# Layer 0's scores: one product of 128 rows and 256 columns for two heads' halves, with zeros in the keys' other rows

## The chip, the cores and the metric

The kernel runs on one core of a Trainium2 chip (trn2). The metric is the device time of one execution in microseconds (us). The engines are TensorE (PE in the profile, with its weight loads as PEld), VectorE (DVE), ScalarE (ACT), GpSimd (POOL) and SyncE (SP), which issues nearly all DMAs.

## What is computed

A trunk of two layers on one sequence of 512 tokens, width 1024. Layer 0 is a sliding attention over chunks of 64 tokens with sinks (16 query heads, 4 key heads of width 64), layer 1 a differential attention; a convolutional feed-forward block stands behind each. Cut to what matters here, layer 0's attention is:

```python
q, k, v = jnp.split(h @ w_in, [1024, 1280], axis=-1)          # 16, 4 and 4 heads of 64
q, k = apply_partial_rope(q, cos, sin), apply_partial_rope(k, cos, sin)
kb, vb = band(k), band(v)                                      # own chunk and the one before
sc = einsum('bcqhgd,bckhd->bchgqk', qc, kb) * HEAD_DIM ** -0.5
sc = where(valid, sc, NEG_INF)                                 # chunk 0 has no chunk before it
p = softmax(concatenate([sc, sink], -1))[..., :-1]
o = einsum('bchgqk,bckhd->bcqhgd', p, vb) @ w_out
```

The kernel keeps single precision by splitting each operand in a rounded high part (`_hi`) and the rest (`_lo`), and by three products for each one: low by high, high by low, high by high.

## The kernel before

Layer 0's attention runs in four units `u` (`UA = 4`), one for each key head. A unit has 256 query columns (four heads), 64 key and 64 value columns, for all 512 tokens in four tiles `t` of 128 tokens. The queries are transposed into `qt_hi`/`qt_lo`, planes 0 and 1: heads 0 and 1 of a plane stand in rows 0 to 63 and 64 to 127 (`e = 0, 1`). Plane 2 holds the unit's keys, in both halves of the rows. A fill of a plane is four transposes on TensorE (`fill_qk`, matmuls of line 653), a copy on ScalarE (`high_qk`, line 1151) and a subtraction on VectorE (`low_qk`, line 1524); fill 2 is the keys'.

`scores_a(u, t)` (line 709) makes the scores of tile t: for each of its two chunks `j`, three products for `e = 0` and three for `e = 1`, alternating, each with 64 rows and 128 columns, into two banks, one for each `e`. In tile 0 a small product of a mask (line 715) takes away the chunk before the first. After it `maxima_a` (line 1546, VectorE), `exps_a` (line 1173, ScalarE, four activations) and `divide_a` (line 1559, VectorE) make the probabilities `prob`, `probs_a` transposes them (line 653, TensorE), `high_p` and `low_p` split them, and `values_a` (lines 542 to 544, into bank `OBK`) makes the outputs, which `high_out_a` (line 1260) and `low_out_a` (line 1695) take out.

The order of all this is written out by hand. In `unit_a(u)` TensorE's small steps are interleaved with slabs of four matmuls of the next units' projection (line 612), or in units 2 and 3 with slabs of three matmuls of the output projection (`out_ahead`); the tuple `n` says how many slabs stand between which steps. The order within unit u is: probs 0, values 0, scores 2, probs 1, values 1, scores 3, fill 0 of unit u+1, probs 2, fills 1 and 2, values 2, scores 0 of unit u+1, probs 3, values 3, scores 1 of unit u+1. ScalarE and VectorE work through their own lists in the same manner, strictly in order: `take` and `low_v` carry projections out, `rope` (line 1505) turns queries and keys once all four tiles are taken, `weights` splits the next weights (lines 1093 and 1457). Each step waits on counting semaphores. `scores_a(u, 0)` waits on `tlo_done` for fill 2, that is, for the keys' low part. In unit 2 the fills 0 and 2 of unit 3 use the same bank, so fill 2 waits for `low_qk` of fill 0.

The few lines that the change turns on are these of `scores_a`:

```python
for m, (a, b) in enumerate(((qt_lo, qt_hi), (qt_hi, qt_lo), (qt_hi, qt_hi))):
    for e in range(2):
        rows = slice(e * HD, (e + 1) * HD)
        ins = pe.matmul(ps[:, s_bank(t) + e, j * P:(j + 1) * P], head_queries(a)[rows, g, :, :],
                        keys_of(b, rows, t, j), start=(m == 0), ...)
```

## Time and profile before

| | |
|---|---|
| median of three runs | 1159.88 us (1158.69 to 1160.02) |
| profiled execution | 1161.6 us, of which the span from the first to the last instruction is 1159.8 us |
| TensorE matmuls busy | 1142.5 us, 99% |
| VectorE, ScalarE, GpSimd busy | 692.2 us (60%), 463.4 us (40%), 3.0 us |
| layer 0's attention, from the first fill to the last values | about 36 to 150 us |
| granted TensorE clock | 0.998 of full |

The duration that the profile gives a matmul is its latency; the pace of a stream of matmuls is read from the distance of their starts. In a timeline, `x2` says that two instructions of one form are merged in the row, and what stands in brackets is the idle time before and what ended it. `64*128 64x128` is a matmul with 64 rows of the array, 128 stationary and 128 streamed columns.

### The profile page before, as it was taken

What the parts mean: (1) busy time and instruction counts of PE and PEld (TensorE: products, weight loads), DVE (VectorE), ACT (ScalarE), POOL (GpSimd) and SP (SyncE); (2) the same over time, 40 slices, a digit from 0 to 9 for tenths busy, and PEclk for the clock granted to TensorE, in tenths of its full rate; (3) what the DMA queues carried; (4) which work ended last, traced back from release to release, by engine and by line L of the source; (5) the groups of instructions that cost most, each with busy time, mean ns of one, the idle gap of its engine ahead of it and who ended that gap; (6) DMA issues with size and microseconds to landing.
All of it is one profiled execution on the core that took longest, in us unless ns stands there. A gap on an engine that the chain in (4) does not pass through costs nothing.

```text
span 1159.8 us, 16141 instructions
## 1 busy us (share of the span) xinstructions
PE 1142.5 (99%) x5796; PEld 970.3 (84%) x5796; DVE 692.2 (60%) x1169; ACT 463.4 (40%) x939; POOL 3.0 (0%) x28
## 2 busy tenths in 40 slices
PE   9999999999999999999999999999999999999997
PEld 9989788888888878888999889787888888888886
DVE  6788856556556553338677777846655655643334
ACT  6777644212212222326555565634221221223324
POOL 1000000000000000000000000000000000000000
PEclk9999999999999999999999999999999999999999
DMA  6311023332333223225122111023333332213222
GB/s 219 81 55 56 28 84 109 109 92 89 109 91 90 72 73 106 93 90 164 55 76 89 56 54 55 1 88 114 107 109 89 92 109 88 74 58 105 90 96 104
DMA packets 144524, 101.96 MB, mean 88 GB/s; under 512 B 12041, under 2 KB 137190, under 8 KB 144486
## 3 DMA queue, kind: packets, MB, share of 16 engines
q1 hardware_dynamic: 144462, 101.45, 28.2%
q8 instruction: 24, 0.39, 0.1%
q14 instruction: 14, 0.11, 0.0%
q10 hardware_dynamic: 24, 0.01, 0.0%
HBM read 99.34 MB, written 2.10 MB: 87 GB/s over the span
## 4 chain that ended last, share of the span: by engine, by line
PE 89%; DVE 7%; ACT 2%; issue 1%; DMA 0%; DVEq 0%; ACTq 0%
PE ps L542 22%; PE ps L544 22%; PE ps L543 22%; PE ps L612 15%; PE ps L653 2%; DVE w_lo L1457 2%; PE ps L801 2%; PE ps L827 1%; PE ps L878 1%; ACT prob L1173 1%; DVE den L1546 1%; DVE ot_lo L1695 1%; ACT w_hi L1093 0%; DVE h_lo L1488 0%; PE ps L552 0%
## 5 line engine op out<-in xcount | busy, mean ns | idle before, releaser
L1093 ACT ACTIVATE w_hi<-raw 128x512 fp32r<-128x512 f32 (+2 forms) x204 | 191.7, 970 | 294.9 <-PE ps L544 294.5
L542 PE MATMUL ps<-h_hi,w_lo 128*128 128x512 f32 x704 | 274.8, 390 | 1.3 <-DVE w_lo L1457 1.3
L544 PE MATMUL ps<-h_hi,w_hi 128*128 128x512 f32 x704 | 273.9, 389 | 0.0
L543 PE MATMUL ps<-h_lo,w_hi 128*128 128x512 f32 x704 | 273.9, 389 | 0.0
L1457 DVE TENSOR_TENSOR w_lo<-raw,w_hi 128x512 fp32r<-128x512 f32 (+2 forms) x204 | 222.5, 1113 | 8.8 <-ACT w_hi L1093 8.7
L542 PEld LDWEIGHTS ps<-h_hi,w_lo 128*128 128x128 f32 x704 | 132.1, 188 | 29.4 <-DVE w_lo L1457 1.7
L543 PEld LDWEIGHTS ps<-h_lo,w_hi 128*128 128x128 f32 x704 | 132.1, 188 | 28.0 <-issue 0.5
L544 PEld LDWEIGHTS ps<-h_hi,w_hi 128*128 128x128 f32 x704 | 132.1, 188 | 27.4
L1793 DVE TENSOR_TENSOR normed<-ps,rstd 128x512 f32<-128x512 f32 x44 | 30.4, 692 | 170.1 <-PE ps L544 161.6
L612 PE MATMUL ps<-w_hi,h_lo 128*128 128x384 f32 x368 | 126.2, 343 | 0.5 <-DVE w_lo L1457 0.5
L612 PE MATMUL ps<-w_hi,h_hi 128*128 128x384 f32 x368 | 126.1, 343 | 0.0
L612 PE MATMUL ps<-w_lo,h_hi 128*128 128x384 f32 x368 | 125.5, 341 | 0.0
L1784 DVE TENSOR_TENSOR u_lo<-u_all,u_hi 128x512 fp32r<-128x512 f32 x44 | 30.4, 692 | 139.9 <-ACT u_hi L1319 139.9
L1319 ACT ACTIVATE u_hi<-u_all 128x512 fp32r (+1 forms) x44 | 27.7, 631 | 149.6 <-PE ps L544 149.6
L612 PEld LDWEIGHTS ps<-w_hi,h_lo 128*128 128x128 f32 x368 | 69.2, 188 | 4.3 <-issue 1.7
L612 PEld LDWEIGHTS ps<-w_lo,h_hi 128*128 128x128 f32 x368 | 69.2, 188 | 0.7
L612 PEld LDWEIGHTS ps<-w_hi,h_hi 128*128 128x128 f32 x368 | 69.2, 188 | 0.4
L542 PE MATMUL ps<-u_hi,w_lo 128*128 128x512 f32 x176 | 68.7, 390 | 0.6 <-DVE u_all L1802 0.3
L542 PE MATMUL ps<-w_hi,u_lo 128*128 128x512 f32 x176 | 68.8, 391 | 0.2 <-DVE w_lo L1457 0.2
L544 PE MATMUL ps<-w_hi,u_hi 128*128 128x512 f32 x176 | 68.5, 389 | 0.0
L543 PE MATMUL ps<-w_lo,u_hi 128*128 128x512 f32 x176 | 68.5, 389 | 0.0
L544 PE MATMUL ps<-u_hi,w_hi 128*128 128x512 f32 x176 | 68.5, 389 | 0.0
(199 smaller groups left out, 1610.7 us busy)
## 6 DMA issues: line engine op xcount, KB each, us to landing
raw<-in_ffn_w_up SPq DMA_DIRECT2D x88, 512.0 KB, 4.5
raw<-in_ffn_w_down SPq DMA_DIRECT2D x44, 512.0 KB, 3.3
raw<-in_b_w_in SPq DMA_DIRECT2D x24, 512.0 KB, 4.8
raw<-in_a_w_in SPq DMA_DIRECT2D x3, 1024.0 KB, 7.3
raw<-in_a_w_out SPq DMA_DIRECT2D x2, 1536.0 KB, 7.2
raw<-in_b_w_out SPq DMA_DIRECT2D x2, 1536.0 KB, 6.4
x_tok<-in_x SPq DMA_DIRECT2D x4, 512.0 KB, 4.3
out<-x_tok SPq DMA_DIRECT2D x8, 256.0 KB, 2.0
```

What stands on the lines that cost most here:

```text
L542: pe.matmul(out_, a_lo, b_hi, start=start, stop=False)
L543: pe.matmul(out_, a_hi, b_lo, start=False, stop=False)
L544: return pe.matmul(out_, a_hi, b_hi, start=False, stop=stop)
L612: ins = pe.matmul(ps[:, pj(u, t), 0:UW], a[:, kc, tok], b[:, kc, :], start=(kc == 0 and m == 0), stop=(kc == KC - 1 and m == 2))
L653: ins = pe.transpose(ps[:, bank, c * P:(c + 1) * P], i, ident[:, :])
L801: pe.matmul(ps[:, s_bank(t) + e, 0:n], a[rows, 0, q], b[rows, 1, 0:n], start=(m == 0), stop=False)
L827: ins = pe.matmul(both, v[:, s, k, :], pt[:, :, k * P:(k + 1) * P], start=(i == 0), stop=(i == len(passes) - 1))
L1093: act.activation(w_hi[:, s, at], raw[:, s, at], ACT.Copy).then_inc(hi_done, 1)
L1319: act.activation(u_hi[:, s, :], u_all[:, bass.ds(f, 1), :], ACT.Copy).then_inc(uhi_done, 1)
L1457: dve.tensor_tensor(w_lo[:, s, at], raw[:, s, at], w_hi[:, s, at].bitcast(F32), ALU.subtract).then_inc(lo_done, 1)
L1784: dve.tensor_tensor(u_lo[:, s, :], u_all[:, bass.ds(f, 1), :].rearrange("p a b -> p (a b)"), u_hi[:, s, :].bitcast(F32), ALU.subtract).the ...
L1793: own.link(dve.tensor_tensor(a, ps[:, 2 * s, :], rstd[:, :], ALU.mult))
```

## The change

The keys move from plane 2 of `qt_hi`/`qt_lo` to tensors of their own, `kz_hi` and `kz_lo`, with two planes `e`: plane e holds the keys in the 64 rows of half e and zeros in the other 64 rows. The zeros are written once, by four memsets on GpSimd at its list's end, for which TensorE waits before its first scores (`kz_done`). `scores_a` then makes for each j three products with all 128 rows and 256 streamed columns (both planes) in place of six with 64 rows and 128 columns, into one bank for each j instead of one for each e; the mask product becomes one of 128 rows and 128 columns. The copies of the keys out of the transposes become two on ScalarE (64 partitions by 512) and two on VectorE, in place of one each. `exps_a` and `maxima_a` read the new placement, with as many instructions and elements as before. Layer 0's probabilities get a tensor of their own, `prob_a`. In unit 2 the order changes: `high_qk` of fill 2 stands before `exps_a(u, 3)` on ScalarE, `low_qk` of fill 2 before `divide_a(u, 3)` on VectorE, and TensorE's slabs go from (…, 2, 0, 1, 0, 4) to (…, 1, 1, 2, 0, 4), with the sixth number's slabs behind fill 2 and not ahead of it.

```diff
--- before.py
+++ after.py
@@ -160,13 +160,17 @@
 
 
             qk = sb("qk", [P, NT, UW], F32, st)
-            qt_hi = sb("qt_hi", [P, 3, T], F32R, st)
-            qt_lo = sb("qt_lo", [P, 3, T], F32R, st)
+            qt_hi = sb("qt_hi", [P, 2, T], F32R, st)
+            qt_lo = sb("qt_lo", [P, 2, T], F32R, st)
             v_hi = sb("v_hi", [P, 2, NT, P], F32R, st)
             v_lo = sb("v_lo", [P, 2, NT, P], F32R, st)
-            prob = sb("prob", [P, 2, 1024], F32, st)
             pt_hi = sb("pt_hi", [P, 2, T], F32R, st)
             pt_lo = sb("pt_lo", [P, 2, T], F32R, st)
+            with ExitStack() as st_a:
+                kz_hi = sb("kz_hi", [P, 2, T], F32R, st_a)
+                kz_lo = sb("kz_lo", [P, 2, T], F32R, st_a)
+                prob_a = sb("prob_a", [P, 2, T], F32, st_a)
+            prob = sb("prob", [P, 2, 1024], F32, st)
         with ExitStack() as st:
             u_all = sb("u_all", [P, FB, T], F32, st)
             u_align = sb("u_align", [P, 64], F32, st)
@@ -213,6 +217,7 @@
         hi_done = sem("hi_done")
         lo_done = sem("lo_done")
         const_done = sem("const_done")
+        kz_done = sem("kz_done")
         ident_done = sem("ident_done")
         pos_done = sem("pos_done")
         posT_tr = sem("posT_tr")
@@ -325,11 +330,11 @@
             return (dst[rows, 2 * u:2 * u + 2, t * P:(t + 1) * P].rearrange("p c (j q) -> p c j q", j=2),
                     src[rows, e, :, :, :])
 
-        def keys_of(tensor, rows, t, j):
-
-            blocks = tensor[rows, 2, :].rearrange("p (b k) -> p b k", b=2 * NT)
+        def keys_of(tensor, t, j):
+
+            blocks = tensor[:, :, :].rearrange("p e (b k) -> p e b k", b=2 * NT)
             step = NT if j or t == 0 else NT - 1
-            return blocks[:, t:t + step + 1:step, :]
+            return blocks[:, :, t:t + step + 1:step, :]
 
         def keys_by_parity(ap):
             return ap.rearrange("p (par t k) -> p t par k", par=2, t=NT)
@@ -533,6 +538,9 @@
                 pool.memset(mask_k[row:row + 1, 3 * HD:4 * HD], NEG).then_inc(const_done, 1)
                 pool.memset(mask_k[row + 32:row + 33, 0:2 * HD], NEG).then_inc(const_done, 1)
             pool.wait_ge(const_done, CONSTS)
+            for tensor in (kz_hi, kz_lo):
+                for e in range(2):
+                    pool.memset(tensor[(1 - e) * HD:(2 - e) * HD, e, :].bitcast(F32), 0.0).then_inc(kz_done, 1)
 
 
         @block.tensor
@@ -697,29 +705,28 @@
 
             def scores_a(u, t):
 
+                if u == 0 and t == 0:
+                    pe.wait_ge(kz_done, 4)
                 if t == 0:
                     pe.wait_ge(tlo_done, fill_no("A", u, 2))
                 if NT * u + t >= 2:
                     pe.wait_ge(plo_done, tile_no("A", u, t - 2))
                 for j in range(2):
-                    g = 2 * t + j
-                    for m, (a, b) in enumerate(((qt_lo, qt_hi), (qt_hi, qt_lo), (qt_hi, qt_hi))):
-                        for e in range(2):
-                            rows = slice(e * HD, (e + 1) * HD)
-                            ins = pe.matmul(ps[:, s_bank(t) + e, j * P:(j + 1) * P], head_queries(a)[rows, g, :, :],
-                                            keys_of(b, rows, t, j), start=(m == 0),
-                                            stop=(m == 2 and (t > 0 or j == 1)))
-                    if t == 0 and j == 0:
-                        for e in range(2):
-                            rows = slice(e * HD, (e + 1) * HD)
-                            pe.matmul(ps[:, s_bank(t) + e, HD:P], mask_q[rows, :], mask_k[rows, 0:HD],
-                                      start=False, stop=True)
+                    g, bank = 2 * t + j, s_bank(t) + j
+                    masked = t == 0 and j == 0
+                    for m, (a, b) in enumerate(((qt_lo, kz_hi), (qt_hi, kz_lo), (qt_hi, kz_hi))):
+                        ins = pe.matmul(ps[:, bank, 0:2 * P], head_queries(a)[:, g, :, :], keys_of(b, t, j),
+                                        start=(m == 0), stop=(m == 2 and not masked))
+                    if masked:
+                        out_ = ps[:, bank, 0:2 * P].rearrange("p (e k) -> p e k", e=2)[:, :, HD:P]
+                        pe.matmul(out_, mask_q[:, :], mask_k[:, 0:HD].unsqueeze(1).broadcast_to((P, 2, HD)),
+                                  start=False, stop=True)
                 ins.then_inc(s_done, 1)
 
             def probs_a(u, t):
 
                 pe.wait_ge(p_done, tile_no("A", u, t))
-                transposes(s_bank(t), (0, 2, 1, 3), [prob[:, t % 2, k * P:(k + 1) * P] for k in range(4)])\
+                transposes(s_bank(t), (0, 2, 1, 3), [prob_a[:, t % 2, k * P:(k + 1) * P] for k in range(4)])\
                     .then_inc(ptr_done, 1)
 
             def values_a(u, t):
@@ -753,7 +760,7 @@
                                   *(out_ahead(0, (dc,), range(6)) for dc in (0, 1, 2)))
                 slabs = chain(projection("A", u + 1, (u + 1) % 2, (2, 3)) if more else (), ahead)
 
-                n = (4, 3, 5, 2, 2, 2, 1, 1, 4) if u + 2 < UA else (4, 3, 5, 2, 2, 0, 1, 0, 4) if more \
+                n = (4, 3, 5, 2, 2, 2, 1, 1, 4) if u + 2 < UA else (4, 3, 5, 2, 1, 1, 2, 0, 4) if more \
                     else (3, 1, 3, 1, 3, 0, 2, 0, 6)
                 probs_a(u, 0)
                 run(slabs, n[0])
@@ -773,9 +780,12 @@
                 run(slabs, n[4])
                 if more and u < UA - 2:
                     fill_qk("A", u + 1, 1)
-                run(slabs, n[5])
+                if u != UA - 2:
+                    run(slabs, n[5])
                 if more:
                     fill_qk("A", u + 1, 2)
+                if u == UA - 2:
+                    run(slabs, n[5])
                 values_a(u, 2)
                 run(slabs, n[6])
                 if more:
@@ -1143,12 +1153,18 @@
 
             def high_qk(kind, u, c):
                 act.wait_ge(tr_done, fill_no(kind, u, c))
-                dst, src = qt_hi[:, c, :], ps[:, qk_bank(u, c), :]
+                src = ps[:, qk_bank(u, c), :]
                 if kind == "A" and c == 2:
-                    dst, src = keys_by_parity(dst), src.rearrange("p (t par k) -> p t par k", t=NT, par=2)
+                    for e in range(2):
+                        rows = slice(e * HD, (e + 1) * HD)
+                        ins = act.activation(keys_by_parity(kz_hi[rows, e, :]), src[rows, :]
+                                             .rearrange("p (t par k) -> p t par k", t=NT, par=2), ACT.Copy)
                 elif kind == "A":
-                    dst, src = head_queries(qt_hi)[:, :, c, :], src.rearrange("p (g q) -> p g q", g=2 * NT)
-                act.activation(dst, src, ACT.Copy).then_inc(thi_done, 1)
+                    ins = act.activation(head_queries(qt_hi)[:, :, c, :], src.rearrange("p (g q) -> p g q", g=2 * NT),
+                                         ACT.Copy)
+                else:
+                    ins = act.activation(qt_hi[:, c, :], src, ACT.Copy)
+                ins.then_inc(thi_done, 1)
 
             def shift_v(u):
 
@@ -1170,8 +1186,8 @@
                 for e in range(2):
                     for j in range(2):
                         k = 2 * e + j
-                        ins = act.activation(prob[:, t % 2, k * P:(k + 1) * P],
-                                             ps[:, s_bank(t) + e, j * P:(j + 1) * P], ACT.Exp,
+                        ins = act.activation(prob_a[:, t % 2, k * P:(k + 1) * P],
+                                             ps[:, s_bank(t) + j, e * P:(e + 1) * P], ACT.Exp,
                                              bias=nb[:, t, k:k + 1], scale=SCALE,
                                              accum_out=rowsum[:, t, k:k + 1])
                 ins.then_inc(exp_done, 1)
@@ -1289,8 +1305,10 @@
                 high_p("A", u, 2)
                 if more:
                     high_qk("A", u + 1, 1)
+                if u == UA - 2:
+                    high_qk("A", u + 1, 2)
                 exps_a(u, 3)
-                if more:
+                if more and u < UA - 2:
                     high_qk("A", u + 1, 2)
                 high_out_a(u, 2)
                 high_p("A", u, 3)
@@ -1514,14 +1532,21 @@
 
             def low_qk(kind, u, c):
                 dve.wait_ge(thi_done, fill_no(kind, u, c))
-                dst, src, hi = qt_lo[:, c, :], ps[:, qk_bank(u, c), :], qt_hi[:, c, :].bitcast(F32)
+                src = ps[:, qk_bank(u, c), :]
                 if kind == "A" and c == 2:
-                    dst, hi = keys_by_parity(dst), keys_by_parity(hi)
-                    src = src.rearrange("p (t par k) -> p t par k", t=NT, par=2)
+                    for e in range(2):
+                        rows = slice(e * HD, (e + 1) * HD)
+                        ins = dve.tensor_tensor(keys_by_parity(kz_lo[rows, e, :]), src[rows, :]
+                                                .rearrange("p (t par k) -> p t par k", t=NT, par=2),
+                                                keys_by_parity(kz_hi[rows, e, :].bitcast(F32)), ALU.subtract)
+                        if e == 0:
+                            own.mark(ins)
                 elif kind == "A":
-                    dst, hi = head_queries(qt_lo)[:, :, c, :], head_queries(qt_hi)[:, :, c, :].bitcast(F32)
-                    src = src.rearrange("p (g q) -> p g q", g=2 * NT)
-                dve.tensor_tensor(dst, src, hi, ALU.subtract).then_inc(tlo_done, 1)
+                    ins = dve.tensor_tensor(head_queries(qt_lo)[:, :, c, :], src.rearrange("p (g q) -> p g q", g=2 * NT),
+                                            head_queries(qt_hi)[:, :, c, :].bitcast(F32), ALU.subtract)
+                else:
+                    ins = dve.tensor_tensor(qt_lo[:, c, :], src, qt_hi[:, c, :].bitcast(F32), ALU.subtract)
+                ins.then_inc(tlo_done, 1)
 
             def shift_v(u):
 
@@ -1540,10 +1565,10 @@
 
             def maxima_a(u, t):
 
-                s = ps[:, s_bank(t):s_bank(t) + 2, 0:2 * P].rearrange("p b (j k) -> p b j k", j=2)
+                s = ps[:, s_bank(t):s_bank(t) + 2, 0:2 * P].rearrange("p j (e k) -> p j e k", e=2)
                 sink = nsink[:, 4 * u:4 * u + 4]
                 dve.wait_ge(s_done, NT * u + t + 1)
-                own.link(dve.tensor_reduce(den[:, t, :].rearrange("p (b j) -> p b j", b=2), s, AX.X, ALU.max,
+                own.link(dve.tensor_reduce(den[:, t, :].rearrange("p (e j) -> p j e", e=2), s, AX.X, ALU.max,
                                            negate=True))
                 own.link(dve.scalar_tensor_tensor(out=nb[:, t, :], in0=den[:, t, :], scalar=SCALE,
                                                   in1=sink, op0=ALU.mult, op1=ALU.min))
@@ -1554,7 +1579,7 @@
                 dve.wait_ge(exp_done, NT * u + t + 1)
                 own.link(dve.tensor_tensor(den[:, t, :], rowsum[:, t, :], es[:, t, :], ALU.add))
                 own.link(dve.reciprocal(rden[:, t, :], den[:, t, :]))
-                p = prob[:, t % 2, 0:T].rearrange("p (h k) -> p h k", h=4)
+                p = prob_a[:, t % 2, :].rearrange("p (h k) -> p h k", h=4)
                 r = rden[:, t, :].unsqueeze(2).broadcast_to((P, 4, P))
                 dve.tensor_tensor(p, p, r, ALU.mult).then_inc(p_done, 1)
 
@@ -1733,8 +1758,9 @@
                     low_qk("A", u + 1, 1)
                 if u == UA - 2:
                     weights_a(u, 3)
+                    low_qk("A", u + 1, 2)
                 divide_a(u, 3)
-                if more:
+                if more and u < UA - 2:
                     low_qk("A", u + 1, 2)
                 low_out_a(u, 2)
                 if more:
```

## Rows read from the trace of the kernel before

**Rows 1.** waits, TensorE, 36 to 140 us: us in total, times, longest

```profile
PE ps L709 <- DVE qt_lo L1524: 1.4, 1, 1.4
PE ps L653 <- DVE qk L1505: 1.2, 3, 0.6
PE ps L653 <- DVE prob L1559: 1.0, 1, 1.0
```

**Rows 2.** the chain that ended last, 36 to 130 us: start, us, what

```profile
48.74 0.82 PE ps L709 x12
...
71.47 0.38 ACT ot_hi L1260
...
87.02 1.09 PE ps L653 x8
...
99.39 0.38 ACT ot_hi L1260
```

**Rows 3.** timeline of TensorE, 48.3 to 49.8 us: start, us, line, operands

```profile
48.34 0.28 PE L543 MATMUL ps<-pt_lo,v_hi 128*128 128x256 f32 x1
48.47 0.28 PE L544 MATMUL ps<-pt_hi,v_hi 128*128 128x256 f32 x1
48.67 0.33 PE L709 MATMUL ps<-qt_hi,qt_lo 64*128 64x128 f32 x2
...
49.49 0.45 PE L612 MATMUL ps<-w_lo,h_hi 128*128 128x384 f32 x1
49.78 0.34 PE L612 MATMUL ps<-w_hi,h_hi 128*128 128x384 f32 x1
```

**Rows 4.** timeline of TensorE in layer 1, two half-array products of 512 columns

```profile
599.96 0.40 PE L801 MATMUL ps<-qt_lo,qt_hi 64*128 64x512 f32 x2
```

**Rows 5.** timeline of TensorE, 93.8 to 95.2 us, around the scores of tile 0

```profile
93.85 0.33 PE L612 MATMUL ps<-w_hi,h_lo 128*128 128x384 f32 x1
94.03 0.34 PE L612 MATMUL ps<-w_lo,h_hi 128*128 128x384 f32 x1
94.29 0.33 PE L709 MATMUL ps<-qt_hi,qt_lo 64*128 64x128 f32 x2
...
95.19 0.66 PE L653 MATMUL ps<-ident,prob 128*128 128x128 f32 x4
```

**Rows 6.** timelines of ScalarE and of VectorE, 87.7 to 94 us

```profile
87.71 0.60 ACT L1151 ACTIVATE qt_hi<-ps 128x512 fp32r<-128x512 f32 x1 [1.49 <-PE ps L653]
...
90.71 0.19 ACT L1169 ACTIVATE es<-sd 128x4 f32<-128x4 f32 x1
...
92.29 0.60 ACT L1151 ACTIVATE qt_hi<-ps 128x512 fp32r<-128x512 f32 x1
...
93.36 0.69 DVE L1524 TENSOR_TENSOR qt_lo<-ps,qt_hi 128x512 fp32r<-128x512 f32 x1
93.96 0.87 DVE L1695 TENSOR_TENSOR ot_lo<-ps,ot_hi 64x256 fp32r<-64x256 f32 x2
```

**Rows 7.** timelines of the three engines, 36.8 to 39.7 us: unit 0's three fills

```profile
36.80 1.58 ACT L1151 ACTIVATE qt_hi<-ps 128x512 fp32r<-128x512 f32 x3 [3.46 <-PE ps L653]
...
37.50 1.89 DVE L1524 TENSOR_TENSOR qt_lo<-ps,qt_hi 128x512 fp32r<-128x512 f32 x3 [1.50 <-ACT qt_hi L1151]
...
39.65 0.33 PE L709 MATMUL ps<-qt_hi,qt_lo 64*128 64x128 f32 x2
```

**Rows 8.** timelines of VectorE and TensorE, 116 to 122 us: unit 2

```profile
116.69 0.68 DVE L1524 TENSOR_TENSOR qt_lo<-ps,qt_hi 128x512 fp32r<-128x512 f32 x1
...
118.49 0.95 DVE L1457 TENSOR_TENSOR w_lo<-raw,w_hi 128x768 fp32r<-128x768 f32 x1
...
120.37 0.68 DVE L1524 TENSOR_TENSOR qt_lo<-ps,qt_hi 128x512 fp32r<-128x512 f32 x1
...
121.10 0.33 PE L709 MATMUL ps<-qt_hi,qt_lo 64*128 64x128 f32 x2 [1.40 <-DVE qt_lo L1524]
122.00 0.66 PE L653 MATMUL ps<-ident,prob 128*128 128x128 f32 x4
```

## The prediction

> **What bounds the kernel now.** I read four views in this order. The waits come first: between 36 and 140 us TensorE's three largest groups of waits come to 3.6 us, and all name VectorE [rows 1]. By its busy share TensorE is the bound, and work taken from it should shorten the kernel. The chain that ended last says something else about this stretch [rows 2]. In the steady unit it enters ScalarE at 71.47 us, with the outputs of a values product, and comes back to TensorE at 87.02 us, with the fill that had waited for `rope`. All that the chain names between the two is ScalarE and VectorE: the exponentials, maxima, weight splits, and rope, each behind the other in its list. From 87.02 it is TensorE again, past the scores of tile 0 at 94.29 [rows 5], until the next values of tile 3 hand over to ScalarE at 99.39. One turn is 27.9 us: 15.6 us of the two small engines, 12.4 us of TensorE. Of the four score tiles of a turn only tile 0 lies in TensorE's part. The others (tiles 1, 2 and 3) lie beside the small engines' 15.6 us, where TensorE has just been on time, as its waits of 0.6 us at the most for `qk` L1505 show [rows 1]. From the values of tile 3 in unit 2 the chain is again ScalarE and VectorE alone, until TensorE's last wait of layer 0.
>
> **What the new product costs and saves.** One tile before: the last values product starts at 48.47, the first pair of half-array products at 48.67, the next projection product at 49.49 and the one behind it at 49.78 [rows 3]. A whole-array product of 256 columns follows its like after 0.12 us [rows 3], so the new tile should be 0.12 + 6 x 0.12 = 0.84 us from 48.47, which puts the projection at 49.31, with the usual distance of 0.17 behind it and not 0.29. That is 0.18 earlier plus 0.12, **0.30 us per tile**. It is not the products that get cheaper: six pairs and the steps around them take 0.82 from 48.67 to 49.49, six at 0.12 take 0.72. What goes is delay on entering and leaving the half-array form: 0.08 in front, 0.10 within and behind, 0.12 at the next product (0.29 against 0.17, the distance of two 384-column products [rows 5]). Bounds: 0 if the delay belongs to something else, and, if 256 columns gathered from two planes ran like the 384-column products (0.17), the tile would take what it takes now. I take the row of the same shape.
>
> The Trainium skill speaks for and against this. "TensorEngine Tiling (Array Packing)", Key Properties, says that a change of the tiling mode drains TensorE; the trace agrees, with 0.20 us from the last values product to the first pair where 0.12 is the pace [rows 3]. "TensorE: Matmul & The Clock Gate", Part 3, says that products on different rows of the array run together, a few ns apart; layer 1 shows two products of 512 columns done within 0.40 us [rows 4], so zeros in half the rows throw something away. By that rule a pair of 128 columns would cost some 0.06 us, and the change would lose 0.06 us six times per tile; layer 0's six pairs take 0.82 us with the steps around them, more than six products of 256 columns [rows 3], so nothing of it is there to lose.
>
> Tile 0 is followed by transposes: from 94.29 to 95.19 it takes 0.90 us with its mask [rows 5]. New: 6 x 0.12, and 0.04 to 0.12 for one mask product of 128 columns, so 0.79, a gain of **0.11**. Its entry delay is part of the next term.
>
> **What the keys' copies cost.** Tile 0's scores wait for fill 2's low part. Now ScalarE finishes the exponentials at 92.29 and copies the keys, VectorE subtracts from 93.36, behind `divide_a`, and the scores start at 94.29; TensorE was at its projection until 94.03 + 0.17 = 94.20 [rows 5, 6]. So there is 0.1 us to spare. The new copy has two parts of 64 partitions, each still 512 long. Three copies in a row take 1.58 and 1.89 us [rows 7], that is 0.49 and 0.60 for each further one. An operation's time goes with what each partition holds: the outputs' copies, 256 long on 64 partitions, still take 0.43 each [rows 6]. Bounds for a half: 0.38 to 0.60 on ScalarE, 0.43 to 0.69 on VectorE; I take 0.49 and 0.60, the same length. ScalarE ends at 92.29 + 0.49 + 0.60 = 93.38, VectorE starts at 93.42, its second half at 94.02, and the result is there 0.73 later (from 120.37 to 121.10 in the one place where TensorE was waiting for it [rows 8]), at 94.75. That is 0.46 later than 94.29; with the gain of 0.11 the steady turn gets **0.35 us longer**, for units 0 and 1 each. VectorE's further 0.6 us pushes `low_out` and the maxima of the next tile 0, which wait for the later scores anyway.
>
> **The start.** Unit 0's fills: ScalarE copies from 36.80 with four instead of three pieces, to 38.87; VectorE takes the keys from 38.91, and they are ready at 38.91 + 0.60 + 0.73 = 40.24 instead of 39.65 [rows 7]. Less the slightly shorter way to tile 0's last product, **+0.57**, on the chain, since TensorE waits 1.0 us for the first `prob` [rows 1]. Then scores 2 of unit 0 at 48.74, which are on the chain [rows 2]: **-0.30**.
>
> **Unit 2**, with the new order, counted from its own fill 0. Fill 2 now stands one slab earlier and waits for `low_qk` of fill 0: 116.69 + 0.73 = 117.42 at the earliest [rows 8], so ScalarE's key copies start about 0.69 later (transposes at 87.02, copy at 87.71 [rows 2, 6]), at 118.11, and end at 119.20. VectorE's weights, 118.49 + 0.95, come last: 119.44, keys ready at 119.44 + 0.60 + 0.73 = 120.77 instead of 121.10. TensorE, which had waited 1.40 us here [rows 8], does one slab more and arrives at the same time. The exponentials of tile 3 start only at 119.09, behind the copies, and take 1.58 (90.71 to 92.29 [rows 6]); with the 0.05 of a release and 1.1 for `divide_a` (two small operations at 0.2 and one as long as a subtraction), `prob` is ready at 121.8 where its transposes began at 122.00: **-0.2**. One slab is then already done; it shortens nothing, since the small engines' chain runs from here to the end of the layer.
>
> **Nothing** for the rest. The four memsets follow a list of 28 GpSimd instructions that is busy for 3.0 us in all, and `kz_done` is needed at 39.65 us [rows 7]. No row shows a memset this large; even at 1 to 5 us each they end in time, and 4 to 20 us would be their price if nothing lay before the first scores. Maxima, exponentials and division have the same instructions and lengths. The scores of unit 3 lie beside the chain. SP's queue isn't touched.
>
> **Sum.** 0.57 - 0.30 + 0.35 + 0.35 - 0.2 = +0.8 us. The profiled execution took 1161.6 us (span 1159.8) and would take 1162.4. The median of the runs lies 1.7 below; on it the forecast is 1159.9 + 0.8 = **1160.7 us**. TensorE's saving of about 4 us goes almost wholly into its own waiting.
>
> **The rivals.** Second: TensorE's saving reaches the end. Eight tiles with 0.30, four (tile 1, with transposes behind) with 0.2, four (tile 0) with 0.11 to 0.16 give 3.7 us, less 0.6 at the start: 1156.8 us. For it speak the 99% and waits as short as 0.6 us [rows 1]; against it the chain between 71.47 and 87.02. It would need lists of ScalarE and VectorE that start earlier with TensorE's earlier scores, and the chain says that these are in order and full. Chance 0.17, and half-way results count here too.
>
> Third, slower: the half copies are dearer than a row of the same length, from crossing into rows 64 to 127 or from the parity order of the keys. All four lie in series before tile 0's scores, in all four fills. Each 0.1 us more on each adds 0.4 us a fill, 1.6 in all; from 0.1 more (0.59 and 0.70) the kernel is slower by over 0.2%, and at 0.2 more it takes 1163.9 us. The bounds above reach just that far. Chance 0.13.
>
> Fourth: the change doesn't rid TensorE of the delay, as when it comes with any change of shape or bank. Then 0.30 and twice 0.11 are lost: 1161.2 us, which is within the forecast's bounds. Chance 0.1, part of "same".
>
> **How the numbers follow.** 0.2% is 2.3 us, about what a measurement of this kernel can tell from no change. Forecast and fourth case: 0.60 + 0.1 = 0.70 within it; 0.17 faster, 0.13 slower. My terms are each uncertain by 0.1 to 0.3 us, and the runs vary by 0.7, which makes 1159.5 to 1161.9 for the likeliest case alone. To leave out no more than 2 in 10 the range goes part of the way to the two others: 1157.5 to 1162.8.
>
> **What the new profile would show.** The six score products of a tile 0.12 apart, with no step at either side; TensorE's waits between 36 and 140 us up from 3.6 to about 7 us, most of it before the fills (`rope`) and before the transposes of `prob`; a wait of 0.4 to 0.5 us for the keys before tile 0's scores in units 0 and 1; the same turn of the chain, 28.3 us instead of 27.9. I am wrong if the turn gets shorter: then TensorE was the bound after all. I am wrong in the other direction if the keys' halves take over 0.6 us each, or if the exponentials of tile 3 in unit 2, now behind the copies, hold up more than the transposes of their own tile.

## The result, and the profile after

| | before | after |
|---|---|---|
| median of 17 runs of each | 1159.87 us | 1161.83 us |
| profiled execution, and its span | 1161.6, 1159.8 us | 1160.94, 1159.2 us |
| TensorE matmuls busy | 1142.5 us, 99% | 1138.0 us, 98% |
| first slab behind unit 0's fills to the last wait in unit 3 | 104.67 us | 107.05 us |

The ratio is 1.0017, with a 95% interval of 1.001 to 1.0024: the changed kernel is 1.96 us slower, just within the 0.2% that I had called no change, in the direction that I had forecast and 2.4 times as far. The interval reaches over the 0.2%, so that the result stayed under it is in part luck. Two of the 17 runs of before took 1852 and 2923 us; without them its median is 1159.61 us, and the difference 2.2 us.

The profiled executions stand the other way round, 1160.94 after 1161.6, for two reasons outside the change. The changed kernel's execution reached its first slab 1.62 us sooner. And in layer 1 the granted clock of before's execution fell to 1.2 GHz for 3.4 us, behind a wait of 1.25 us, while the other's stayed full behind the same wait. TensorE's timeline and the table of stretches (length, busy time of each engine; the third number from the end is PEclk, the granted clock), before and then after:

```profile
751.38 0.86 PE L653 MATMUL ps<-ident,prob 128*128 128x128 f32 x3 [1.25 <-DVE prob L1577]
...
750.00:755.00 5.00, 3.75 (x15) 3.00 (x12) 4.64 (x10) 1.87 (x5) 0.00 (x0) 0.66 0.07 11
...
752.17 0.55 PE L661 MATMUL ps<-ident,prob 128*128 128x128 f32 x3 [1.25 <-DVE prob L1602]
...
750.00:755.00 5.00, 3.75 (x22) 2.87 (x23) 4.67 (x10) 2.57 (x6) 0.00 (x0) 1.00 0.00 0
```

From the end of this wait to the end of the next it is 38.21 us (to 789.59) before and 36.72 (to 788.89) after, so the lower clock cost 1.5 us there. So I compare the two by distances inside layer 0: from the start of the first projection slab behind unit 0's twelve transposes (37.39 us before, 35.77 after) to the last of layer 0's values products that waited (142.06 and 142.82). That stretch became 2.38 us longer, which accounts for the median's 1.96 within its interval (1.2 to 2.8).

The busy times in the page of the changed kernel (us, share of the span, instructions):

```profile
PE 1138.0 (98%) x5696; PEld 965.2 (83%) x5696; DVE 695.3 (60%) x1173; ACT 466.0 (40%) x943; POOL 5.0 (0%) x32
```

Its waits of TensorE between 36 and 140 us (us in total, times, longest):

```profile
PE ps L661 <- DVE qk L1523: 2.5, 3, 1.0
PE ps L718 <- DVE kz_lo L1539: 2.0, 3, 0.8
PE ps L661 <- DVE prob_a L1584: 2.0, 3, 1.3
PE ps L550 <- DVE pt_lo L1563: 1.4, 1, 1.4
```

Before, a fourth group stands behind the three of [rows 1]:

```profile
PE ps L542 <- DVE pt_lo L1538: 0.7, 1, 0.7
```

TensorE has 4.5 us less of modelled busy time. Some 2 us of that go with before's slower clock in layer 1: the kernel before with one slab moved (below), whose clock stayed full there, has 1140.4 us. The four groups of waits come to 7.9 us, where the four of before came to 4.3. The keys' low part was waited for once before, 1.4 us in unit 2 (`qt_lo` [rows 1]); now it is waited for three times (`kz_lo`), at the start and in the two turns, and no more in unit 2. The other groups are what TensorE's saving turned into: it is early at `rope`, at `prob_a` and at `pt_lo`.

The scores of tile 2 in unit 0, timeline of TensorE (start, us, line, operands):

```profile
47.93 0.28 PE L552 MATMUL ps<-pt_hi,v_hi 128*128 128x256 f32 x1
48.05 0.28 PE L718 MATMUL ps<-kz_hi,qt_lo 128*128 128x256 f32 x1
48.17 0.28 PE L718 MATMUL ps<-kz_lo,qt_hi 128*128 128x256 f32 x1
...
48.65 0.28 PE L718 MATMUL ps<-kz_hi,qt_hi 128*128 128x256 f32 x1
48.77 0.34 PE L620 MATMUL ps<-w_lo,h_hi 128*128 128x384 f32 x1
48.95 0.34 PE L620 MATMUL ps<-w_hi,h_hi 128*128 128x384 f32 x1
```

From 47.93 to 48.95 it is 1.02 us; before, from 48.47 to 49.78, it was 1.31 [rows 3]. So the new product does what it should: every step is 0.12 us, and the extra 0.08, 0.10 and 0.12 us on the way in and out of the half-array form are gone.

Tile 0 of unit 2, whose scores stand between fill 0 of unit 2 and fill 0 of unit 3, on TensorE, ScalarE and VectorE; what stands in brackets is the idle time ahead and what ended it:

```profile
93.81 0.34 PE L620 MATMUL ps<-w_lo,h_hi 128*128 128x384 f32 x1
94.78 0.39 PE L718 MATMUL ps<-kz_hi,qt_lo 128*128 128x256 f32 x1 [0.62 <-DVE kz_lo L1539]
95.00 0.28 PE L718 MATMUL ps<-kz_lo,qt_hi 128*128 128x256 f32 x1
95.12 0.28 PE L718 MATMUL ps<-kz_hi,qt_hi 128*128 128x256 f32 x1
95.24 0.23 PE L722 MATMUL ps<-mask_k,mask_q 128*128 128x128 bf16 x1
95.28 0.36 PE L718 MATMUL ps<-kz_hi,qt_lo 128*128 128x256 f32 x1
95.48 0.28 PE L718 MATMUL ps<-kz_lo,qt_hi 128*128 128x256 f32 x1
95.59 0.28 PE L718 MATMUL ps<-kz_hi,qt_hi 128*128 128x256 f32 x1
95.71 0.49 PE L661 MATMUL ps<-ident,prob_a 128*128 128x128 f32 x3
...
92.08 1.20 ACT L1160 ACTIVATE kz_hi<-ps 64x512 fp32r<-64x512 f32 x2
93.30 0.77 ACT L1276 ACTIVATE ot_hi<-ps 64x256 fp32r<-64x256 f32 x2
...
93.31 1.41 DVE L1539 TENSOR_TENSOR kz_lo<-ps,kz_hi 64x512 fp32r<-64x512 f32 x2
94.75 0.88 DVE L1720 TENSOR_TENSOR ot_lo<-ps,ot_hi 64x256 fp32r<-64x256 f32 x2
```

TensorE has nothing more to do from 93.98 on and waits until the second half of the low part is done. From ScalarE's key copy to the scores it was 2.00 us (92.29 to 94.29 [rows 5, 6]) and is now 2.70 (92.08 to 94.78). The two halves on ScalarE take 1.20 us together and on VectorE 1.41, which is twice a whole copy's own 0.60 and twice 0.71: one doesn't begin before the other has ended. And the tile itself, from its first product to the transposes, takes 0.93 us and not 0.79.

The two turns, from fill 0 of one unit to fill 0 of the next, in the changed kernel:

```profile
58.24 0.66 PE L661 MATMUL ps<-ident,qk 128*128 128x128 f32 x4 [0.48 <-DVE qk L1523]
...
86.81 0.66 PE L661 MATMUL ps<-ident,qk 128*128 128x128 f32 x4 [0.99 <-DVE qk L1523]
...
115.40 1.09 PE L661 MATMUL ps<-ident,qk 128*128 128x128 f32 x8 [0.98 <-DVE qk L1523]
```

They are 28.57 and 28.59 us, where they were 27.92 and 27.91 (59.10, 87.02 [rows 2] and 114.93). TensorE waits a whole microsecond at the two fills that end the turns, 0.4 to 0.5 more than before: it is early for `rope` and yet the turn is longer, since what lengthened it stands on the other engines.

The whole stretch in five parts, for this and all further kernels, each from the starts of TensorE's instructions: (A) the first slab to the transposes of `prob` of unit 0's tile 0, (B) from there to fill 0 of unit 1, (C, D) the two turns, (E) from fill 0 of unit 3 to the last wait.

| kernel | A | B | C | D | E | sum |
|---|---|---|---|---|---|---|
| before | 7.18 | 14.53 | 27.92 | 27.91 | 27.13 | 104.67 |
| after | 8.30 | 14.17 | 28.57 | 28.59 | 27.42 | 107.05 |
| halves alone | 8.12 | 14.49 | 28.60 | 28.60 | 29.44 | 109.25 |
| one copy | 7.15 | 14.20 | 27.70 | 27.68 | 26.67 | 103.40 |
| old order in unit 2 | 8.30 | 14.19 | 28.58 | 28.59 | 29.45 | 109.11 |
| before, slab moved | 7.20 | 14.52 | 27.61 | 27.67 | 26.94 | 103.94 |
| after, slab moved | 8.30 | 14.20 | 28.29 | 28.29 | 27.08 | 106.16 |
| after, two slabs | 8.31 | 14.19 | 28.27 | 28.30 | 27.07 | 106.14 |
| halves pipelined | 8.01 | 14.17 | 28.41 | 28.41 | 27.39 | 106.39 |
| two full copies | 7.96 | 14.18 | 28.35 | 28.34 | 27.00 | 105.83 |
| keys first | 8.01 | 14.20 | 28.42 | 28.42 | 26.99 | 106.04 |
| keys first, slab moved | 8.01 | 14.18 | 28.13 | 28.13 | 26.33 | 104.78 |
| weights first | 8.00 | 14.18 | 27.35 | 27.35 | 27.02 | 103.90 |
| no mask | 8.18 | 14.20 | 28.46 | 28.44 | 27.42 | 106.70 |

### The profile page after: what moved, and what is told of

Read it like the earlier page. It is cut to its first block, busy times and chain, and to the rows that moved or that the text cites. A ratio compares the mean times of both kernels' runs of the same rounds, so it can differ in the third digit from the quotient of the medians.

```text
span 1159.2 us, 15953 instructions
## 1 busy us (share of the span) xinstructions
PE 1138.0 (98%) x5696; PEld 965.2 (83%) x5696; DVE 695.3 (60%) x1173; ACT 466.0 (40%) x943; POOL 5.0 (0%) x32
## 4 chain that ended last, share of the span: by engine, by line
PE 86%; DVE 8%; ACT 5%; issue 1%; DMA 0%; SPq 0%; DVEq 0%; ACTq 0%
PE ps L550 22%; PE ps L551 22%; PE ps L552 22%; PE ps L620 13%; PE ps L661 2%; DVE w_lo L1475 2%; PE ps L811 2%; PE ps L837 1%; ACT prob_a L1189 1%; ACT w_hi L1103 1%; PE ps L888 1%; DVE den L1571 1%; DVE ot_lo L1720 1%; DMA raw<-in_a_w_in 0%; DVE h_lo L1506 0%
```

## The experiments

### The keys' copies in halves, and nothing else

The kernel before with the copy of the keys (fill 2) done in two parts of 64 partitions, on ScalarE (below) and likewise on VectorE. The products stay as they were.

```diff
-                act.activation(dst, src, ACT.Copy).then_inc(thi_done, 1)
+                for e in range(2):
+                    rows = slice(e * HD, (e + 1) * HD)
+                    ins = act.activation(dst[rows], src[rows], ACT.Copy)
+                ins.then_inc(thi_done, 1)
```

> The kernel before, with its half-array scores, but with the keys' copies (ScalarE) and subtractions (VectorE) each made in two parts of 64 partitions. Theory 1 (the split copies are the loss; they stand on the chain before tile 0's scores in every unit): about +0.9 us at the start, +0.65 in each of two steady turns and +0.7 in unit 2, nothing regained: 1162.8 us, ratio 1.0025, and the halves' starts 0.58 to 0.71 us apart. Theory 2 (the loss comes from the whole-array products, from their entry after a wait and the mask): within 0.3 us of the kernel before.

Measured: 1163.73 us, ratio to before 1.0031 (1.0019 to 1.0043). The turns become 28.60 us, as in the changed kernel, and TensorE waits 0.62 us for the keys in each. So the longer turn comes from the halves alone. Of its other loss 0.94 us is in part A and 2.31 in part E, and the next experiment but one shows why E is so long.

### One copy, the new product kept

The changed kernel with one copy of 128 partitions into plane 0, on each engine; plane 1 stays zero. It leaves out the second heads' own scores, and has all the new products.

```diff
-                    for e in range(2):
-                        rows = slice(e * HD, (e + 1) * HD)
-                        ins = act.activation(keys_by_parity(kz_hi[rows, e, :]), src[rows, :] ...
+                    ins = act.activation(keys_by_parity(kz_hi[:, 0, :]), src[:, :] ...
```

> The changed kernel with one copy of the keys per precision part: all 128 partitions go into plane 0, plane 1 stays zero (so the second head of each pair has no scores of its own: it leaves that part of the computation out; all instructions of TensorE are as in the changed kernel). Theory 1: what is left is the gain of tile 2 in unit 0 (-0.36 us) and a little in unit 2, so 1159.3 us, ratio 0.9995. Theory 2: still 1 to 2 us above the kernel before. Third theory (TensorE is the bound and its saved 3.7 us come through once the copies are out of the way): 1156.5 us.

Measured: 1158.80 us, 0.9987 (0.9978 to 0.9996). With the second copies gone the kernel is 1.1 us faster than before, and its trace 1.27 us shorter in the stretch. Against the changed kernel the second copies cost 1.15 us in A, 0.9 in each turn and 0.75 in E, together 3.65 us; against the kernel before, the products alone bring 0.03 in A, 0.33 in B, 0.22 and 0.23 in the turns, and together with the new order 0.46 in E. The two don't simply add up. With the old products the halves cost 0.68 us in a turn (above), with the new ones 0.9; and the products' 0.22 come through only where the keys aren't waited for, since with the halves in place the new products change a turn by 0.03 and 0.01 us (28.60 to 28.57 and 28.59). Both halves of the forecast's picture are there; only their sizes are not mine.

### Unit 2 in its old order

The changed kernel with fill 2's steps in unit 2 where they were: behind the slab on TensorE, behind `exps_a(u, 3)` on ScalarE, behind `divide_a(u, 3)` on VectorE.

```diff
-                n = ... (4, 3, 5, 2, 1, 1, 2, 0, 4) if more
+                n = ... (4, 3, 5, 2, 2, 0, 1, 0, 4) if more
-                if u == UA - 2:
-                    high_qk("A", u + 1, 2)
                 exps_a(u, 3)
-                if more and u < UA - 2:
+                if more:
                     high_qk("A", u + 1, 2)
```

> The changed kernel with unit 2 in the order of the kernel before (slabs, high part of fill 2 behind the exponentials of tile 3, low part behind their division). If the new order bought time: scores of tile 0 of unit 3 come 0.8 us later than in the kernel before, counted from the unit's fill 0, against 0.3 for the values behind them with the new order, so 0.5 us slower than the changed kernel, 1162.3 us. If it cost time (the exponentials behind the copies): 0.3 to 0.5 us faster than it.

Measured: 1163.71 us, 1.0035 (1.0022 to 1.0047), with a stretch 2.06 us longer than the changed kernel's, all of it in E. I had expected 0.5. TensorE's timeline in this kernel:

```profile
122.54 0.39 PE L718 MATMUL ps<-kz_hi,qt_lo 128*128 128x256 f32 x1 [2.12 <-DVE kz_lo L1534]
...
125.08 0.63 PE L551 MATMUL ps<-ot_lo,w_hi 128*128 128x512 f32 x1
125.50 0.63 PE L552 MATMUL ps<-ot_hi,w_hi 128*128 128x512 f32 x1
125.93 0.63 PE L550 MATMUL ps<-ot_hi,w_lo 128*128 128x512 f32 x1
...
126.66 0.39 PE L552 MATMUL ps<-ot_hi,w_hi 128*128 128x512 f32 x1
126.89 0.39 PE L550 MATMUL ps<-ot_hi,w_lo 128*128 128x512 f32 x1
```

And its table of stretches, as above:

```profile
118.00:122.00 4.00, 2.42 (x16) 1.82 (x14) 3.90 (x9) 3.59 (x14) 0.00 (x0) 1.00 0.02 4
122.00:126.00 4.00, 3.46 (x15) 3.13 (x16) 2.83 (x7) 1.11 (x5) 0.00 (x0) 0.63 0.00 0
126.00:130.00 4.00, 4.00 (x24) 3.52 (x23) 1.26 (x5) 1.73 (x8) 0.00 (x0) 0.94 0.00 0
```

The keys' wait is 2.12 us, and about half a microsecond behind it the granted clock leaves full speed: products of 512 columns follow each other after 0.43 us where 0.23 is the pace, which is 1.2 instead of 2.4 GHz, until about 126.5. The keys come 1.0 us later than in the changed kernel (6.89 us behind fill 0 against 5.89); the other 1.0 us of E is lost behind them, at the lower clock. The halves alone in the kernel before have the same wait of 2.12 us and the same fall (a granted clock of 0.84 and 0.73 in the last two of these stretches), and so most of their extra 2.31 us in E. Between 36 and 146 us the waits of up to 1.46 us did this in no kernel here. But the length of the wait doesn't settle it: in layer 1 the clock fell behind the same wait of 1.25 us in five of the fourteen traces (before, halves alone, old order, after with the slab moved, weights first) and stayed full in nine. "TensorE: Matmul & The Clock Gate" of the Trainium skill has the two levels and says in Part 1 that the lower one comes after idling; the traces agree, in that all these falls stand behind a wait. What else decides is open. The new order of unit 2 was thus part of the change for good reason: without it the change would have cost about twice as much (3.8 us and not 2.0 by the medians).

### One slab less ahead of values 3, in both kernels

The last number of `n` is the slabs between probs 3 and values 3, which scores 1 of the next unit and its maxima stand behind; what is taken off it runs behind those scores. Were TensorE the one that is late at the fills, this would change little; if it holds up the small engines at scores 1, it shortens the turn. Once in the kernel before, once in the changed one, and once more with two slabs:

```diff
-                n = (4, 3, 5, 2, 2, 2, 1, 1, 4) if u + 2 < UA else (4, 3, 5, 2, 1, 1, 2, 0, 4) if more
+                n = (4, 3, 5, 2, 2, 2, 1, 1, 3) if u + 2 < UA else (4, 3, 5, 2, 1, 1, 2, 0, 3) if more
```

The kernel before keeps its own numbers, with 3 in place of the last 4; with two slabs it is 2.

> The kernel before with one slab (units 0, 1: four projection matmuls; unit 2: three of the output projection) moved from ahead of values of tile 3 to behind the next scores 1, in three turns. It leaves TensorE's work the same. If a turn is a chain of TensorE's part (fill 0 to values 3) and the small engines' part, each turn gets shorter by the slab, 0.7 us: 1157.8 us, ratio 0.9982. If TensorE's total work is the bound: no difference.

Measured: 1159.39 us, 0.9996 (0.9987 to 1.0005). The turns are 0.31 and 0.24 us shorter, and the wait at the fill fell from 0.56 to 0.20 us. I had expected far more. A slab is 0.7 us of TensorE, but only 0.36 us of waiting could be given back at the fill; what is left of the wait, 0.20, is near the 0.17 us at unit 1's fill, where TensorE comes latest. So, as I read it, beyond that its own work sets the time.

> The changed kernel with the same slab moved as in e4 (from ahead of values of tile 3 to behind the next scores 1, in units 0 to 2). In e4 the turn fell by 0.31 us only, since the kernel before leaves TensorE 0.56 us of waiting in a turn to be filled. The changed kernel leaves it 0.99 us ahead of the fills in the same place. If TensorE's saved time is there but lies in the wrong part of the turn: 0.6 to 0.7 us less in each of three turns, 1159.9 us. If the changed kernel has lost it for good: 0.3 a turn as in e4, 1160.9 us or more.

Measured: 1160.59 us, 1.0008 (0.9999 to 1.0017). The turns are 28.29 us, 0.28 and 0.30 shorter, and 0.34 goes in E. The wait for `rope` is still 0.9 us, so here it isn't TensorE's work that stops the gain.

> As e5, with two slabs moved. The wait of 0.99 us takes a slab and a half at most: 0.9 to 1.1 us less in each turn if nothing else comes late, 1159.0 us; at values of tile 3 its low part (ready 1.2 us ahead of TensorE now) comes last, and the transposes of prob of tile 0 go 0.7 us later on ScalarE's list, so 1159.9 us if that decides.

Measured: 1160.48 us, 1.0009 (1.0000 to 1.0018), turns of 28.27 and 28.30: a second slab brings nothing, with 0.8 us of waiting for `rope` left. What comes next is, by my reading of the trace, a second chain beside scores 1: the keys' copies, tile 0's scores and its exponentials, which no slab lengthens; no run takes it away alone. Both kernels had a slab where it cost some 0.3 us a turn, and the change has nothing to do with that.

### The halves, one behind the other on two engines

In the changed kernel VectorE waits for both of ScalarE's halves. Here the first has a semaphore of its own, so that VectorE subtracts half 0 while ScalarE copies half 1.

```diff
+                        if e == 0:
+                            ins.then_inc(khalf, 1)
...
+                    dve.wait_ge(khalf, u + 1)
+                        if e == 1:
+                            dve.wait_ge(thi_done, fill_no(kind, u, c))
```

> The changed kernel with a semaphore of its own for the first half of the keys' high part, so that VectorE subtracts half 0 while ScalarE copies half 1. At the start VectorE waits 0.2 us and starts its key halves 1.3 us after ScalarE starts: 0.3 to 0.6 us are saved, on the chain. In the steady turns VectorE is behind its division until 0.1 us before it may start: 0.1 us each. In sum 0.6 us less than the changed kernel, 1161.2 us. If the halves were held up by each other on VectorE and not by ScalarE: no difference.

Measured: 1160.61 us, 1.0007 (0.9998 to 1.0016). The stretch is 0.66 us shorter than the changed kernel's: 0.29 in A, 0.16 and 0.18 in the turns, 0.03 in E. A turn could get no more: in the changed kernel `divide_a`'s last operation starts on VectorE at 92.54, the next can follow it after some 0.61 us, at 93.15, and the halves start at 93.31, so 0.16 us is all there was. In this run they follow it after 0.61 (93.54 to 94.15).

### Two full copies

The changed kernel with both copies over all 128 partitions, plane 0 and plane 1 alike (the heads of a pair are then not kept apart). As many copies, as long, but both on the same partitions.

```diff
-                        rows = slice(e * HD, (e + 1) * HD)
+                        rows = slice(0, P)
```

> The changed kernel with both copies of the keys made on all 128 partitions, by 512, so no zeros are left in the planes (it leaves the separation of the two heads out, so the scores are sums over both). Asks why the halves start 0.58 to 0.71 us apart where whole copies start 0.49 and 0.60 apart. If the change of partitions keeps two operations from overlapping: 0.49 and 0.60 apart here. If it is their order on the same source or the semaphore behind the first: 0.59 and 0.71 here as well.

```profile
91.43 1.09 ACT L1161 ACTIVATE kz_hi<-ps 128x512 fp32r<-128x512 f32 x2
...
92.55 1.29 DVE L1541 TENSOR_TENSOR kz_lo<-ps,kz_hi 128x512 fp32r<-128x512 f32 x2
```

1.09 and 1.29 us for two (timelines of ScalarE and VectorE) against 1.20 and 1.41 for the halves (above). One whole copy is 0.60 and 0.69, so the second adds 0.49 and 0.60, exactly the pitches of the three fills [rows 7]. Twice the rows, and quicker: an operation overlaps the end of the one before it when both use the same 128 partitions, and doesn't when it goes to the other half. This settles my mis-sized term: not the parity order of the keys, nor the semaphore, which are the same here. In its one run the kernel took 1159.63 us, where the kernel before took 1159.98 beside it, which is too little for a verdict by the time; its stretch is 1.22 us shorter than the changed kernel's.

It isn't having half the partitions that parts a half from what stands ahead of it. ScalarE's timeline in the changed kernel at unit 0's fills:

```profile
35.17 1.09 ACT L1163 ACTIVATE qt_hi<-ps 128x512 fp32r<-128x512 f32 x2 [3.14 <-PE ps L661]
36.14 1.20 ACT L1160 ACTIVATE kz_hi<-ps 64x512 fp32r<-64x512 f32 x2
```

The whole copies end at 36.26, and the first half, which begins at partition 0 as they do, starts at 36.14. It is the second half that waits, and so does what comes behind the second half and begins at partition 0 again: the outputs' copy at 93.30 (92.08 + 1.20, above), and in unit 2 even an operation on all 128 partitions at 119.82 (118.60 + 1.20, below). In these rows two operations overlap where they begin at the same partition and not where they don't. No trace here has an operation that begins at partition 0 right behind a first half, so what the half size does by itself isn't told apart.

### The keys' fill first

A larger one: in units 1 to 3 the keys' fill comes first and the two of the queries behind it, into banks of their own, the halves pipelined as above; both chunks' scores share a bank, and in unit 2 the weights' part stands later. The keys are then ready before TensorE asks for them. The core of it:

```diff
+        def block_of(u, c):
+            return c if u == 0 else (2, 0, 1)[c]
-                    g, bank = 2 * t + j, s_bank(t) + j
+                    g, bank, at = 2 * t + j, s_bank(t), slice(j * 2 * P, (j + 1) * 2 * P)
```

> The changed kernel with the keys' fill moved to the first of a unit's three fills (units 1 to 3), so that its split copies lie where ScalarE (1.5 us) and VectorE (0.8 us) stand idle, and the last fill before the scores is a queries' one with single copies. Both chunks' scores go into one bank, which frees banks for the second and third fill. In unit 0 the halves overlap as in e7; in unit 2 VectorE's last weight part goes behind the low part of tile 3's prob. If the place of the split copies is the loss: 0.3 us less at the start, 0.8 less in each steady turn (27.8 instead of 28.57), 0.7 less in unit 2, so 1159.2 us, ratio 0.9994. If the split copies cost the same wherever they stand: no less than e7's 1160.6 us.

Measured: 1161.11 us, 1.0006 (0.9997 to 1.0015), turns of 28.42. The wait for the keys is gone from the turns, but another of the same size has taken its place, in a projection slab; TensorE's timeline:

```profile
92.10 0.44 PE L629 MATMUL ps<-w_hi,h_lo 128*128 128x384 f32 x1 [0.91 <-DVE w_lo L1495]
```

VectorE does the keys' halves at 89.65 and so comes to the weights' split only at 91.08, for which the slab waits. What I had taken off one chain I had put on the next.

> As e9, with the slab of e5 moved. In e5 the turn fell by 0.28 us, until a second chain of ScalarE and VectorE (from the transposes of tile 3's prob by way of the next tile 0's exponentials) came last. If that stands beside the keys' copies: again 0.3 us in each of three turns, 1158.4 us, ratio 0.9987. If both are the same chain: as e9.

The same with the slab moved: 1159.51 us, 0.9992 (0.9983 to 1.0001), turns of 28.13, and the weights' waits of 0.93 and 0.94 us. Then VectorE's order as well, the weights ahead of the keys' halves:

```diff
-                if more:
-                    low_qk("A", u + 1, 0)
                 if u != UA - 2:
                     weights_a(u, 3)
                 low_p("A", u, 2)
+                if more:
+                    low_qk("A", u + 1, 0)
```

> As e10, with VectorE's order behind the maxima of tile 3 changed to: last weight part, low part of prob of tile 2, keys' two halves, low part of the second fill. In e10 TensorE waits 0.94 us for that weight part in each of two turns, since the keys' halves went ahead of it, and 0.58 us for the low part of prob in unit 2. If these waits are what took the place of the wait for the keys: the turn falls from 28.13 to about 27.4 us, twice, and unit 2 by 0.3: 1157.8 us, ratio 0.998. If VectorE's full list is the bound whatever its order: as e10, 1159.5 us.

```profile
PE ps L670 <- DVE qk L1543: 2.3, 3, 0.9
...
PE ps L559 <- issue: 1.1, 1, 1.1
PE ps L735 <- DVE kz_lo L1566: 0.5, 1, 0.5
```

(From its waits between 36 and 140 us.) Measured: 1159.25 us, where the kernel before took 1160.78 beside it, 0.9987 (0.9978 to 0.9996). The turn is 27.35 us, 0.56 below that of before, and the keys are waited for only in unit 0. This version beats both kernels, but not by what I had expected of it, and by its stretch it is 0.77 us ahead of the kernel before, half of the medians' 1.53. Against the kernel before with its one slab moved it is level in the trace (103.90 and 103.94 us of stretch): its turns are 0.26 and 0.32 us better and B 0.34, its start is 0.80 us worse and E 0.08. In part E it is 0.69 us longer than its predecessor, with a wait of 1.11 us that the profile gives only as "issue". It stands at the fifth slab of the output projection, which in the program waits for the low part of unit 3's second fill (`bank_free(0, 4)`; in the changed kernel that fill used the slab's bank). VectorE does this subtraction from 118.22 to 118.91, and TensorE goes on at 119.01; so this wait, left over from the old banks, is the likely cause. No run leaves it out.

### The mask left out

The changed kernel without tile 0's mask product, which leaves out that the first chunk of the tile is cut off from the one before.

```diff
-                    masked = t == 0 and j == 0
+                    masked = False
```

> The changed kernel without the mask product of tile 0 (it leaves out that part of the computation: the first chunk then also sees keys that it should not). Tile 0's scores take 0.93 us from the first product to the transposes in the changed kernel where I forecast 0.79. If the mask's change of type delays the product behind it: 0.12 us between all products here, and 0.81 us (0.22 for the first, after its wait, and 5 x 0.12). If the second chunk's first product is slow for another reason: 0.89 us.

```profile
95.41 0.39 PE L718 MATMUL ps<-kz_hi,qt_lo 128*128 128x256 f32 x1 [0.62 <-DVE kz_lo L1539]
95.64 0.28 PE L718 MATMUL ps<-kz_lo,qt_hi 128*128 128x256 f32 x1
...
96.11 0.28 PE L718 MATMUL ps<-kz_hi,qt_hi 128*128 128x256 f32 x1
96.23 0.49 PE L661 MATMUL ps<-ident,prob_a 128*128 128x128 f32 x3
```

In its one run the kernel took 1161.44 us, and the kernel before 1160.58 beside it. The tile takes 0.82 us (95.41 to 96.23) instead of 0.93, so the mask costs 0.11: its own 0.04 and 0.08 at the product behind it, whose follower starts after 0.20 us and not 0.12 (95.28 to 95.48, above). The other step stays: the first product after a wait is followed after 0.22 or 0.23 us. Both explain why tile 0 gained nothing. Whether the mask's data type or its short stream delays the next product isn't told apart.

## Why the prediction was right and wrong

**What bounds it: right.** For more than half of the turn the chain is with the small engines, and of the 1.31 us that the two second halves take (0.60 and 0.71) the turns got 0.7 to 0.9 longer. TensorE has less work and the kernel is slower. The rest of the turn is TensorE's, as the prediction had it: in the kernel before a slab moved out of it made the turns 0.31 and 0.24 us shorter. Of the second rival (TensorE's saving comes through) only what "one copy" shows is real: 1.27 us in the whole stretch, and not 3.7.

**The product: right in its size.** 0.30 us a tile forecast, 0.29 measured at tile 2, and 0.36 along part B, against 0.30. The fourth rival, that the delay comes with any change of shape or bank, is out. "TensorEngine Tiling (Array Packing)", Key Properties, of the Trainium skill calls it a drain on each change of the tiling mode; the six products without any step on either side agree with that, and so does tile 0, which lost only what the mask and the wait put back.

**Tile 0: wrong by 0.14 us in each turn.** I had put the mask at 0.04 to 0.12 and the six products at their steady 0.12. The first product behind a wait takes 0.22 to its follower, and the one behind the mask's product 0.20. Tile 0 takes 0.93 us where it took 0.90 [rows 5]: a loss of 0.03 in place of the gain of 0.11.

**The keys' halves: the step that failed.** "I take 0.49 and 0.60, the same length": they are 0.60 and 0.71, for the second half doesn't overlap the first. In a turn that is 0.10 on ScalarE, 0.11 on VectorE and 0.03 on the way to TensorE: 2.70 us from the copy to the scores, where I had 2.46. My own row could have told me: the outputs' copies of 256 on 64 partitions take 0.87 for two and 0.43 for one [rows 6], which is no overlap at all, beside three whole ones that do overlap [rows 7]. I had used that row only for the length. This is the third rival, at its own threshold: I had said that from 0.1 us more on each the kernel is slower by over 0.2%, and it is 0.1 more and 0.17% slower. With tile 0's 0.14, and 0.05 to 0.08 back elsewhere, the turn is 0.65 to 0.68 us longer, not 0.35.

**The start: +1.12 us, not +0.57.** The keys come 0.89 us later in relation to the first slab instead of 0.59 (0.08 on ScalarE, 0.11 on VectorE, 0.11 until TensorE starts), tile 0 hands over 0.10 later and not sooner, and another 0.13 goes between the maximum and the transposes of `prob`.

**Unit 2: +0.29 us, not -0.2.** Timelines of ScalarE, of VectorE and of TensorE in the changed kernel:

```profile
118.60 1.20 ACT L1160 ACTIVATE kz_hi<-ps 64x512 fp32r<-64x512 f32 x2 [0.54 <-PE ps L661]
119.82 0.20 ACT L1185 ACTIVATE es<-sd 128x4 f32<-128x4 f32 x1
...
121.57 0.16 DVE L1580 TENSOR_TENSOR den<-rowsum,es 128x4 f32<-128x4 f32 x1 [0.34 <-ACT prob_a L1189]
...
117.90 0.66 PE L661 MATMUL ps<-ident,qk 128*128 128x128 f32 x4 [0.27 <-DVE qt_lo L1545]
...
122.73 0.66 PE L661 MATMUL ps<-ident,prob_a 128*128 128x128 f32 x4 [0.34 <-DVE prob_a L1584]
```

Counted from fill 0 (115.40), fill 2 stands at 2.50 and the keys' copy at 3.20, as I had them (2.49 and 3.18). The exponentials then start at 4.42 and not 4.16, 0.24 of it by the halves again (the second waits for the first, and the exponentials for the second), VectorE's division 0.12 later still by the exponentials and their release, and its own way takes 1.16 and not 1.1. `prob` is transposed at 7.33 instead of 6.87, where it was 7.07 before [rows 8]. That is what I had named as a way to be wrong: the exponentials of tile 3, behind the copies, hold up their own tile. The order is right all the same: the old one costs 2 us more.

**The sum.** The misses are 0.55 at the start, 0.30 and 0.33 in the turns, 0.5 in unit 2, less 0.06 in B: 1.6 us on the 0.77 of the forecast, and the stretch became 2.38 us longer. All but the last go the same way, so the forecast was not saved by errors that cancel. The waits went from 4.3 us (I had counted three of the four groups, 3.6) to 8.2 (with a last one of 0.3 for `qt_lo`), where I had 7; the wait for the keys is 0.62 and not 0.4 to 0.5.

## What to carry to other kernels

When an operation is split, look for two rows of it in succession on the same and on different partitions: the pitch of whole ones says nothing of halves. Before taking work from the engine that is 99% busy, follow the chain through one turn: here it was with the others for more than half of it, and the two copies that the leaner product asked for cost each turn more than the product saved. And look at the granted clock behind the waits of TensorE: with the lower clock behind a wait of 2.12 us the old order cost 2.0 us, when its keys came 1.0 us later, and two executions of kernels this alike can differ by 1.5 us in layer 1 by the clock alone.

## What the runs showed of the hardware

- ScalarE and VectorE: of two operations in a row on the same 128 partitions the second adds 0.49 and 0.60 us at 512 elements; on different halves of the partitions it adds 0.60 and 0.71, its whole duration. A first half begins 0.12 us before a whole copy ahead of it ends; an operation on all partitions behind a second half waits for its end (119.80, 119.82).
- TensorE: a product of 128 columns in bf16 between single-precision ones costs 0.04 us itself and 0.08 at the next. The first product after a wait has its follower after 0.22 us in place of 0.12.
- The granted clock fell to 1.2 GHz for some 3.4 us behind both waits of 2.12 us, and behind a wait of 1.25 us in layer 1 in five traces of fourteen; it stayed full behind others of up to 1.46 us in layer 0, and behind one of 1.59 us ahead of it (halves alone, at 11.96 us). In layer 1 this cost 1.5 us. In 23 runs of the kernel before, the 11 with a mean granted clock of 0.998 or less have a median of 1160.75 us and the 12 others 1159.35.
- The four memsets of 64 partitions by 512 (GpSimd) took 1.10 us for the first two and 1.09 for the others, from 4.22 to 6.47 us, and ended long before the first scores.
